# The input projection of the last block of a network: 16 column blocks taken in pairs by seven half-size products

### What is the reference?

```python
h = rms_norm_2(x, norm1_g)                     # 512 x 1024
proj = h @ w_in                                # 1024 x 2560
hy_in, q, k, v, pool_in = jnp.split(proj, cuts, axis=-1)
# hyena mixer: taps, then a long convolution by its spectrum
u = short_conv(hy_in, sw, sb)
x0, x1, v_ = jnp.split(u, 3, axis=-1)
z = v_ * x1
y_hy = (irfft(rfft(z) * rfft(filt)) + z * skip) * x0
# neighbourhood attention: 8 heads of 64, scale 64 ** -0.5, a bias from a table
y_na = neighbourhood_attention(q, k, v, rpb)
y_pool = pool_mixer(pool_in, pool_w, pool_scale)
mixed = concatenate([rms_norm_2(y_hy), rms_norm_2(y_na), rms_norm_2(y_pool)])
x = x + mixed @ w_out
x = x + expert_choice_moe(rms_norm_2(x), w_router, w_gate, w_up, w_down)   # 16 experts
return rms_norm_2(x, final_g)
```

### What was edited?

The 16 blocks are grouped into eight pairs (`COLUMNS`). Of each pair, tokens, channels and columns are halved, and the four quarter results come from seven products of 4 slices and 256 tokens each (two of them into one bank, "e", then two each into "b" and "c" and one into "d") with sums of weights made by GpSimd (`column_sums`), sums of rows made by VectorE (`column_rows`), and sums of results made by VectorE (`column_joint`). ScalarE copies only bank "e". The four pairs `EARLY` have their "e" products on the first half of the tokens, where the four blocks were begun before. The scale of `q` moves into the bias sum of the scores; the bias is multiplied by its inverse. The spectrum product is split by rows: its first half stands between the unfoldings, the second after the first scores, the folding after the second ones. Some loads move (`slab`). The diff, cut to its core:

```diff
-EARLY_COLUMNS = [("hy", 4), ("hy", 5), ("pool", 0), ("pool", 1)]
+COLUMNS = [("hy", 4), ("pool", 0), ("hy", 0), ("hy", 2)] + [("qk", m) for m in range(NH // 2)]
+EARLY = 4
...
-    for tag, m in EARLY_COLUMNS:
-        yield (tag, m), "act"
-    for m in range(4):
-        yield ("hy", m), "act"
-    yield ("q2", 0), "act"
-    yield ("k2", 0), "dve"
+    def columns(n):
+        if n >= EARLY:
+            yield ("cols", n, "e"), "act"
+        for part in "bcd":
+            yield ("cols", n, part), "dve"
+
+    for n in range(EARLY + 1):
+        yield from columns(n)
...
+        cols_set = (0, 1, 0, 1, 0, 2, 3, 2)
...
-        for n in range(2):
-            slab(("inverse", n), rows_of(a["inverse"][n]), 2, T, 4096 + 1024 * n, ("hy", 3))
+        slab(("bias",), None, NH, 256, 38912, ("cols", EARLY, "d"))
         slab(("q2", 1), w_cols(wi, 1024, 256), KT, 256, 20480, ("v2", 3))
         slab(("k2", 1), w_cols(wi, 1536, 256), KT, 256, 22528, ("v2", 3))
-        half_slabs(("out2",), a["w_out_2"], (24576, 20480), (("k2", 1), ("k2", 3)))
...
+        slab(("out2", 0), w_cols(a["w_out_2"], 0, 512), KT, 512, 24576, ("cols", EARLY + 1, "d"))
+        for n in range(2):
+            slab(("inverse", n), rows_of(a["inverse"][n]), 2, T, 4096 + 1024 * n, ("cols", EARLY + 3, "d"))
+        slab(("out2", 1), w_cols(a["w_out_2"], 512, 512), KT, 512, 20480, ("cols", EARLY + 3, "d"))
...
+        def column_weights(engine, n):
+            tag, m = COLUMNS[n]
+            if tag != "qk":
+                engine.wait_ge(*slab_landed((tag, m)))
+                w = cut(slabs[(tag, m)][3], KT, 256)
+                one, two = w[:, :, 0:P], w[:, :, P:2 * P]
+            else:
+                one, two = [cut(slabs[(x, m // 2)][3], KT, 256)[:, :, P * (m % 2):P * (m % 2) + P] for x in ("q2", "k2")]
+                for x in ("q2", "k2"):
+                    engine.wait_ge(*slab_landed((x, m // 2)))
+            return one[:, 0:4], one[:, 4:8], two[:, 0:4], two[:, 4:8]
...
+            def column_sums(n):
+                s1, s2, s4 = cols_s[cols_set[n]]
+                if n == 0:
+                    pool.wait_ge(filled, nth(("out", 1, 4, 1)))
+                elif n == 5:
+                    pool.wait_ge(filled, nth(("cols", 2, "d")))
+                elif n == 6:
+                    pool.wait_ge(filled, nth(SPECTRA[-1]))
+                elif n == 1:
+                    pool.wait_ge(cols_rows, 8)
+                else:
+                    pool.wait_ge(filled, nth(("cols", n - 2, "d")))
+                a11, a12, a21, a22 = column_weights(pool, n)
+                pool.tensor_tensor(s1, a21, a22, ALU.add).then_inc(cols_summed, 1)
+                pool.wait_ge(cols_summed, 4 * n + 1)
+                pool.tensor_tensor(s2, s1, a11, ALU.subtract).then_inc(cols_summed, 1)
+                pool.tensor_tensor(a21, a11, a21, ALU.subtract).then_inc(cols_summed, 1)
+                pool.wait_ge(cols_summed, 4 * n + 2)
+                pool.tensor_tensor(s4, a12, s2, ALU.subtract).then_inc(cols_summed, 1)
...
+            def column_product(bank, c, w, x):
+                for k in range(4):
+                    mm = pe.matmul(strips(bank[:, c:c + 256]), w[:, k, :], x(k), start=(k == 0), stop=(k == 3))
+                return mm
+
+            def columns_early(n):
+                a11, a12, _, _ = column_weights(pe, n)
+                bank = job_bank(("cols", n, "e"))
+                column_product(bank, 0, a11, lambda k: strips(UT[:, k, :])[:, :, 0:32])
+                column_product(bank, 256, a12, lambda k: strips(UT[:, 4 + k, :])[:, :, 0:32]).then_inc(filled, 1)
+
+            def columns_late(n):
+                _, _, a21, a22 = column_weights(pe, n)
+                s1, s2, s4 = cols_s[cols_set[n]]
+                t1, t2, t3, t4 = [lambda k, t=t: strips(t[:, k, :]) for t in cols_t]
+                pe.wait_ge(cols_summed, 4 * n + 4)
+                if n == 0:
+                    pe.wait_ge(cols_rows, 8)
+                bank = job_bank(("cols", n, "b"))
+                column_product(bank, 0, s2, t2)
+                column_product(bank, 256, a21, t3).then_inc(filled, 1)
+                bank = job_bank(("cols", n, "c"))
+                column_product(bank, 0, s1, t1)
+                column_product(bank, 256, s4, lambda k: strips(UT[:, 4 + k, :])[:, :, 32:64]).then_inc(filled, 1)
+                column_product(job_bank(("cols", n, "d")), 0, a22, t4).then_inc(filled, 1)
...
+                for n in range(EARLY):
                     if n in (1, 2):
                         pre(layer + 1, n + 1, u_rows[(n + 1) % 2])
-                    some_rows(name, 0)
+                    columns_early(n)
...
-            for name in EARLY_COLUMNS:
-                some_rows(name, 1)
-            projection_cm("hy", 1, 4, UT)
-
-            def pair_projection2(tag, m):
-                channel_major(tag, m, need_slab(pe, (tag, m // 2)), P * (m % 2), UT)
+            for n in range(EARLY):
+                columns_late(n)
...
-                    pair_projection2("q2", m)
-                    pair_projection2("k2", m)
+                    columns_early(EARLY + m)
+                    columns_late(EARLY + m)
...
+            def column_rows(i):
+                dve.wait_ge(*drained(("u", 2, i, 1)))
+                t1, t2, t3, t4 = [t.rearrange("p k (s r) -> p k s r", s=8)[:, :, :, 16 * (i - 2):16 * (i - 1)] for t in cols_t]
+                rows = lambda k, i: UT[:, 4 * k:4 * k + 4, :].rearrange("p k (s r) -> p k s r", s=8)[:, :, :, 16 * i:16 * i + 16]
+                b11, b12, b21, b22 = rows(0, i - 2), rows(0, i), rows(1, i - 2), rows(1, i)
+                dve.tensor_tensor(t1, b12, b11, ALU.subtract).then_inc(cols_rows, 1)
+                dve.tensor_tensor(t3, b22, b12, ALU.subtract).then_inc(cols_rows, 1)
+                dve.wait_ge(cols_rows, 4 * (i - 2) + 1)
+                dve.tensor_tensor(t2, b22, t1, ALU.subtract).then_inc(cols_rows, 1)
+                dve.wait_ge(cols_rows, 4 * (i - 2) + 3)
+                dve.tensor_tensor(t4, b21, t2, ALU.subtract).then_inc(cols_rows, 1)
+
+            def column_joint(n):
+                tag, m = COLUMNS[n]
+                u2, u3, u4 = cols_u[n]
+                first = cols_first[n]
+                part = lambda name, c: led.bank(("cols", n, name))[:, c:c + 256]
+
+                def put(slot, late, one, two):
+                    if tag == "qk":
+                        dst = (q2, k2)[slot][m % 2].rearrange("p (s t) -> p s t", s=8)[:, :, 32 * late:32 * late + 32]
+                        one, two = [x.rearrange("p (s t) -> p s t", s=8) for x in (one, two)]
+                    else:
+                        row_ = hy[:, m + slot, 1:T + 1] if tag == "hy" else praw[:, m + slot, :]
+                        dst = row_.rearrange("p (r s c) -> p s r c", r=8, s=8)[:, :, 4 * late:4 * late + 4, :]
+                        one, two = [x.rearrange("p (s r c) -> p s r c", s=8, r=4) for x in (one, two)]
+                    return dve.tensor_tensor(dst, one, two, ALU.add)
+
+                dve.wait_ge(*drained(("cols", n, "e")))
+                put(0, 0, first[:, 1, :], first[:, 0, :])
+                dve.wait_ge(filled, nth(("cols", n, "b")))
+                step(dve.tensor_tensor(u2, part("b", 0), first[:, 0, :], ALU.add))
+                dve.tensor_tensor(u3, part("b", 256), u2, ALU.add).then_inc(by_dve, 1)
+                dve.wait_ge(filled, nth(("cols", n, "c")))
+                step(dve.tensor_tensor(u4, part("c", 0), u2, ALU.add))
+                put(1, 1, part("c", 0), u3)
+                put(0, 1, part("c", 256), u4).then_inc(by_dve, 1)
+                dve.wait_ge(filled, nth(("cols", n, "d")))
+                put(1, 0, part("d", 0), u3).then_inc(by_dve, 1)
...
+                else:
+                    column_rows(2)
                 turned(3)
+                if layer == 1:
+                    column_rows(3)
...
-            for n in range(4, 8):
-                unfolded(n, fh)
+            def spectrum_product(j, part):
+                rows = slice(j, 4, 2)
+                zr, zi, hr, hi = [x[:, rows, c:c + 256] for x in (fh, hs) for c in (0, 256)]
+                one, two = tmp2[:, 0:2, :], tmp2[:, 2:4, :]
+                if part == 0:
+                    step(dve.tensor_tensor(one, zr, hr, ALU.mult))
+                    step(dve.tensor_tensor(two, zi, hi, ALU.mult))
+                elif part == 1:
+                    step(dve.tensor_tensor(zr, zr, hi, ALU.mult))
+                    step(dve.tensor_tensor(zi, zi, hr, ALU.mult))
+                else:
+                    step(dve.tensor_tensor(hr, one, two, ALU.subtract))
+                    dve.tensor_tensor(hi, zr, zi, ALU.add).then_inc(products, 1)
+                    dve.wait_ge(products, j + 1)
+
+            def spectrum_folded():
+                lower, upper = slice(0, 2), slice(2, 4)
+                hr, hi = hs[:, :, 0:256], hs[:, :, 256:512]
```

(127 more changed lines are left out.)

3 lines of the change are left out of this document (removed).

### Where does the old version spend its time?

One profiled execution on the slowest core, in us unless ns is written; L12 is line 12 of the kernel. 1 busy time (PEld: TensorE's weight loads), 2 busy tenths in 40 slices (PEclk: granted clock), 3 DMA queues, 4 the chain that ended last, 5 costly groups with the idle time before them and its releaser, 6 DMA issues. The chain is left out here.

```text
span 2019.2 us, 20600 instructions
## 1 busy us (share of the span) xinstructions
PE 1902.7 (94%) x8184; PEld 966.0 (48%) x8184; DVE 741.7 (37%) x1544; ACT 392.6 (19%) x779; POOL 274.9 (14%) x366
## 2 busy tenths in 40 slices
PE   8999999999999999999996999998899998989887
PEld 3688844444566444645553343434334343434333
DVE  2456676543887666056434011111100111110012
ACT  1133331205564021013210111110100110110012
POOL 2433200002887000002200000000000000000000
PEclk9999999999999999999997999999999999999999
DMA  9033321112212423211608999999999999999996
GB/s 279 15 84 84 124 106 42 54 57 77 63 42 67 156 84 113 56 63 43 250 4 347 394 428 427 428 427 429 426 428 427 428 427 428 427 428 427 428 427 237
DMA packets 103469, 488.69 MB, mean 242 GB/s; under 512 B 5839, under 2 KB 51242, under 8 KB 78800
## 3 DMA queue, kind: packets, MB, share of 16 engines
q1 hardware_dynamic: 99904, 478.69, 59.2%
q0 software_dynamic: 3184, 8.58, 1.4%
q10 hardware_dynamic: 288, 0.11, 0.0%
HBM read 485.23 MB, written 2.38 MB: 241 GB/s over the span
## 5 line engine op out<-in xcount | busy, mean ns | idle before, releaser
L1638 PE MATMUL bank<-arena 128*64 128x512 f32 x1920 | 429.5, 604 | 45.4 <-DMA arena<-in_w_up 45.0
L1638 PEld LDWEIGHTS bank<-arena 128*64 128x64 f32 x1920 | 147.5, 139 | 323.0 <-issue 322.9
L1010 PE MATMUL bank<-arena 128*128 128x512 f32 x608 | 265.8, 594 | 0.1
L1040 PE MATMUL bank<-arena 128*128 128x512 f32 x560 | 243.4, 593 | 0.6 <-ACT arena L1814 0.6
L1590 PE MATMUL bank<-arena 128*64 128x512 f32 x896 | 208.5, 624 | 5.0 <-DMA arena<-in_w_down 5.0
L2910 DVE SCALAR_TENSOR_TENSOR arena<-bank,small,arena 64x512 f32<-64x512 f32 x64 | 47.9, 757 | 384.0 <-ACT arena L1980 381.2
L1010 PEld LDWEIGHTS bank<-arena 128*128 128x128 f32 x608 | 113.8, 190 | 139.0 <-issue 138.9
L2881 DVE TENSOR_TENSOR arena<-arena,bank 128x512 f32<-128x512 f32 x64 | 42.4, 686 | 342.8 <-PE bank L1568 341.7
L1040 PEld LDWEIGHTS bank<-arena 128*128 128x128 f32 x560 | 105.3, 190 | 129.6 <-issue 128.2
L1715 ACT ACTIVATE arena<-bank 128x512 f32<-128x512 f32 (+3 forms) x118 | 63.5, 542 | 373.7 <-PE bank L1010 97.9
L1153 PE MATMUL bank<-arena 128*128 128x256 f32 x616 | 134.8, 380 | 0.0
(11 more groups left out here) (333 smaller groups left out, 2012.7 us busy)
## 6 DMA issues: line engine op xcount, KB each, us to landing
arena<-in_w_up SPq DMA_DIRECT2D x60, 2048.0 KB, 25.4
arena<-in_w_gate SPq DMA_DIRECT2D x59, 2048.0 KB, 23.6
arena<-in_w_down SPq DMA_DIRECT2D x56, 2048.0 KB, 26.6
arena<-in_w_down SPq DMA_DIRECT2D x16, 1024.0 KB, 14.2
arena<-in_att_w_in SPq DMA_DIRECT2D x24, 512.0 KB, 7.4
arena<-in_rec_w_in SPq DMA_DIRECT2D x12, 1024.0 KB, 5.6
arena<-in_w_gate SPq DMA_DIRECT2D x10, 1024.0 KB, 8.1
arena<-in_ple_w_gate SPq DMA_DIRECT2D x4, 2048.0 KB, 12.5
```

Of the source, the lines that this page charges most:

```text
L1010: mm = pe.matmul(bank[:, :], w[:, k, c:c + P], xT[:, k, :], start=(k == 0), stop=(k == KT - 1))
L1040: mm = pe.matmul(bank[:, :], x[:, k, :], w[:, k, :], start=(k == 0), stop=(k == 3))
L1638: mm = pe.matmul(banks[f][64 * part:64 * part + 64, :], xe[:, k, CAP * (e % 2):CAP * (e % 2) + CAP], w[:, kk, 512 * f:512 * f + 512], star ...
```

### What were the times without the change?

| what | before |
|---|---|
| time, median of 3 runs | 2023.81 us (2021.13 to 2024.42) |
| the profiled execution's own time | 2021.04 us |
| its span (first to last instruction) | 2019.2 us |
| mean granted clock of TensorE | 0.981 |
| TensorE (PE) busy | 1902.7 us, 94% |
| TensorE's weight loads (PEld), overlapping it | 966.0 us, 48% |
| VectorE (DVE) busy | 741.7 us, 37% |
| ScalarE (ACT) busy | 392.6 us, 19% |
| GpSimd (POOL) busy | 274.9 us, 14% |
| DMA | 488.69 MB, 242 GB/s on the mean |

### Did it help?

Run time went down by 0.54%.

The changed kernel takes 2013.01 us (median of four runs, 2011.89 to 2013.59) where the kernel before took 2024.12 us (four runs): a ratio of 0.9946, 95% interval 0.9934 to 0.9959, or 11.1 us less. A second set, taken later, gave 2012.92 us (five runs) against 2023.98 us (nine runs), 0.9950 (0.9936 to 0.9963). The profiled execution took 2011.89 us with a span of 2010.0 us, 9.2 us less than the span before; its mean granted clock was 0.982.

A forecast was written before the change was run, and what follows sets the result against it. TensorE was taken to bound the stage before the router. Savings of 13.9 plus 1 less 1.5 us gave 13.4, about 12.5 us with something unforeseen, so 2011.3 us, range 2006.5 to 2018.5 us.

The forecast's parts named there:

- The products save 13.9 us, 8.7 of them before the values.: Projection products on TensorE: 13.9 us less, 8.7 us for five pairs before the values, 5.2 us for three between the heads.
- 110 us less 97.4 us: TensorE's column products: sixteen blocks of eight 512-column products take 110 us, the change's 224 products of 256 columns 97.4 us.
- What the stage saves, the end shows.: Stage from 800 us to the router: what TensorE saves there should show at the end nearly one for one.
- GpSimd's sums fit beside the products, and the row sums and late loads cost little.: Beside TensorE's products: GpSimd's 5.6 us per pair fit; row sums lose up to 1 us, late inverse matrices 0.5 us.
- The 1.5 us that the forecast set aside: Loss taken off the saving: up to 1 us for VectorE's row sums, 0.5 us for the late-loading inverse matrices.
- The wait for the first scaled probabilities shrinks by 1 us, since the spectrum product is split.: TensorE's wait of 1.27 us at the first heads: about 1 us goes, the spectrum product no longer standing in one piece.
- its way to slower: GpSimd's sums stretch to 13 us per pair beside VectorE; four pairs wait 4.3 us each, ending near 2030 us; slower 0.05.
- VectorE's added sums stand where it mostly idles.: Each pair adds seven VectorE sums at about 0.42 us, 3 us, where VectorE mostly idles.

### Why was the prediction right, and where a term was wrong?

The kernel became 11.1 us faster, by TensorE's saved work: 16 blocks of eight products became eight pairs of seven half-size products. When the seventh product of each pair was made twice, so that the work was as before, the time went back to 2026.6 us, 4.2 us above the kernel before on that chip; 2.8 us of this stand in the stage itself (195.6 us for 192.9 us from its first product to the output product), most of them in the loss at the first heads that is told below. The forecast was 12.5 us less, so direction and size held, the size partly by luck: the two profiles show 9.2 us, and the other 2 us of the medians' difference are not explained.

*The products save 13.9 us, 8.7 of them before the values.* Nearly right, though the forecast's own figures, 110 us less 97.4 us, give 12.6 us: its 13.9 us price the dropped eighth product at the half-size rate. The traces give 13.4 us: the values started 8.4 us earlier, and the products of each of the three pairs between the heads take 12.35 us for 14.00 us. Making the seventh product twice cost 11.8 us between the first early product and the output product; the rest of its 13.9 us fell into TensorE's waits between the heads.

*What the stage saves, the end shows.* In the two profiles it does: the output product starts 9.0 us earlier and the span is 9.2 us shorter. The medians differ by 11.1 us; the profiled execution of before, 2021.04 us, lies below all four of its timed ones (2021.13 to 2024.44 us), and what makes its executions differ by 3 us wasn't settled.

*GpSimd's sums fit beside the products, and the row sums and late loads cost little.* Right for the first five pairs: four of GpSimd's weight sums take 5.1 us at 1.27 us each, and the products from 809.82 us on have no gap. VectorE's row sums ended at 816.3 us, ahead of their use, and the product with the inverse matrices, which now load late, began without a wait. The 1.5 us that the forecast set aside for the row sums and these loads was not spent.

*The wait for the first scaled probabilities shrinks by 1 us, since the spectrum product is split.* This is the step that failed. The wait grew from 1.27 to 3.29 us, and the first pair of column blocks between the heads, from the start of its products to the start of the next pair's, took 23.6 us where it had taken 21.3 us, although its products are 1.7 us shorter. The split did what was forecast: put alone into the kernel before, it removed the wait, and the pair took 19.3 us. But the change also put GpSimd's weight sums of the seventh pair beside that stretch of VectorE. VectorE's scaling of 1.07 us took 3.76 us beside them, a spectrum instruction of 0.68 us took 1.64 us, and behind the longer wait TensorE's transposes ran at the 1.2 GHz level, 1.11 us instead of 0.66 us for four. With only these sums held back until the scaling was done, the same scaling took 1.07 us, the wait was gone, the clock stayed at the higher level, and the kernel took 2008.8 us instead of 2012.9 us on the same chip. So 4.1 us that could have been gained (3.6 us of the stage) were lost to the overlap of GpSimd and VectorE. The forecast had named such a stretching as its way to slower, but had looked for it in GpSimd's sums and not in VectorE's instructions.

*VectorE's added sums stand where it mostly idles.* Right for the first five pairs, not for the pair at the first heads: even with GpSimd's sums held back TensorE waited 1.61 us there for the last sum of results, and the pair took 20.0 us, 2.4 us above the 17.6 us that 21.27 us less 1.65 us of products and 2.0 us from the split would give.

Together, in the stage: 13.4 us of products and 2.0 us from the split, less 3.6 us for the overlap, 2.4 us for the rest of that pair and 0.4 us in small gaps of the next one, make the 9.0 us of the traces. With the spectrum product whole again behind the first scores the pair took 28.3 us and the kernel 2019.1 us, 3.3 us below the kernel before on its chip: most of the gain needs the split too.

On the overlap the Trainium skill, "SBUF — State Buffer", section "SBUF: two separate sides", says that GpSimd and VectorE share one pair of memory ports, held exclusively for a whole instruction, and that it concerns VectorE's instructions with two SBUF inputs or in a two-port mode. The trace agrees: a VectorE sum of two SBUF operands of 128x256 took 0.42 us while GpSimd was idle and 1.25 us beside a GpSimd sum, while one with an operand in PSUM took 0.42 us beside one too. Which mode the scaling, with its one SBUF operand, ran in, no run here shows.

### What carries over to other kernels?

When work is handed to GpSimd, look at which VectorE instructions will stand beside it: here those that read only SBUF took two to four times as long beside GpSimd's weight sums of 512 elements (0.69 and 1.64 us, 0.42 and 1.25 us, 1.07 and 3.76 us), and the engine that waited for them paid. Work that is early enough can wait for the critical VectorE instruction: holding four sums back returned 4.1 us here. Price a saving on the leading engine stretch by stretch, as far as the next wait: where the engine waits anyway, shorter products only lengthen the wait. With the seventh product made twice, the pair at the first heads took as long as without (23.63 and 23.61 us).

### What was not expected of the hardware?

Behind TensorE's wait of 3.29 us the granted clock stood at 0.50, and it was back at 1.00 some 3 us after its transposes had begun; behind waits of 1.27 us in the kernel before, and of 1.57 us with the seventh product made twice, it stood at 1.00 and four transposes took 0.66 us.

In the profile with the seventh product made twice a VectorE instruction on SBUF of 64x512 took 5.99 us at 638.46 us. The same instruction in the changed kernel:

```profile
637.39 0.59 DVE L2715 TENSOR_SCALAR arena<-arena 64x512 f32<-64x512 f32 x1
```

In the other profiles it took 0.59 to 0.62 us. GpSimd ran a row of multiplications beside it without a pause, the last of which ended at 644.16 us, and the next VectorE instruction began at 644.48 us. In this one profile VectorE seems to have been kept out for the whole row and not for one instruction; in the others GpSimd ran the same row and VectorE got in between, and why it went otherwise here stays open. VectorE was 1.1 us late already ahead of this instruction; that it made the other 3.3 of the 4.3 us by which the stage began late is likely, but it was not tried apart.
